# Seven products for more second weight units of five feed-forward networks, and one low part moved ahead of a gate product

## The chip, the cores and the metric

The kernel runs on one core of a Trainium2 chip. The metric is the device time of one execution in microseconds (us), median of several runs. TensorE is called PE in the profile, VectorE DVE, ScalarE ACT, GpSimd POOL, and the queue that loads the weights SP.

## The reference

A sequence of 512 tokens of width 1024 passes through a first model of two layers and one layer of a second model, all in fp32. Each layer of the first model has two feed-forward networks around a mixer, the second model one behind its mixer, five networks in all (numbered 0 to 4 here, as in the code):

```
x = x + 0.5 * swiglu(rmsnorm(x, g), w_in, w_out)      # networks 0 to 3
x = x + g2 * swiglu(modulate(rmsnorm(x), sh2, sc2), w_ffn_in, w_ffn_out)   # network 4
swiglu(h, w_in, w_out): a, b = split(h @ w_in); (silu(a) * b) @ w_out
```

The hidden width is 2816. `sh2`, `sc2` and four more vectors come from `mod = silu(c) @ w_ada + b_ada`, a product of two vectors with a matrix of 1024 x 6144.

## The kernel before

**Products.** Everything is feature-major: a tile holds 128 features by 512 tokens. Every fp32 operand is kept as a high and a low part, and a product is three matrix products (high by high, high by low, low by high; function `three`, lines 2605 to 2607). Weights come in units of 1024 x 256 (1 MB). The input side of a network has 22 units in 11 pairs: the first unit of pair i gives 256 columns of `a`, the second 256 columns of `b`. The output side (`residual`) has 12.

**Life of a unit.** SP loads it into `RAW[u % 2]` as soon as the low part of unit u - 2 is done. ACT writes the high part `WH` (line 604), once PE is through with unit u - 2. DVE writes the low part `WL` (line 1455). PE then does 48 matmuls of 512 columns: a plain unit.

**Seven products.** For units in `SEVEN` (first units of a pair) and `SEVEN_B` (second units), a unit is taken as a 2 x 2 block matrix, tokens likewise, and seven block products replace eight: 84 matmuls of 256 columns (`seven`). For that DVE does `raw_sums` (lines 1759 to 1769: the low parts of the plain blocks, and four sums of blocks in place), ACT the sums' high parts (line 792), DVE their low parts (`sums_low`, line 1776). Behind the unit, DVE puts the products together (`joined`, lines 1790 to 1798).

**Order of DVE's work.** It is written out by hand, and DVE takes it strictly in that order. Iteration i of `ffn_seven` is: `gated(i - 1)` (scaling of `b` and the gate product, lines 1728 to 1735; for a second unit of seven products it begins with `joined(i - 1, 1)`); the second unit's low part or its sums; `joined(i)`; `raw_sums(i + 1)`; `scaled_seven(i)` (line 1805); `sums_low(i + 1)`; and in networks 0 to 2 a half of `conditioning`. Iteration i begins, on the schedule, when PE begins the first unit of pair i.

**Conditioning.** Networks 0 to 2 ("carries") also compute `mod`, on DVE: 16 halves a network, each of 8 multiply-adds (lines 1611 and 1614). Every second half ends with a transpose and a reduction (lines 1620 and 1622, `turned_sums`). `ADA_IN` says behind which part of iteration i a half stands (second entry: at its end), `ADA_OUT` how many stand beside each output unit. The halves are taken in order, without and with the transpose in turn.

**What PE waits for.** Besides the parts of the weights, the first unit of pair i waits at its start for `a_ready`, which `scaled_seven(i - 1)` raises (networks 0 to 3; `silu_ready` in network 4). The second unit waits for `g_mul`, the gate product of pair i - 1:

```
pe.wait_ge(T["g_mul" if s else "a_ready" if N_NORM[FFN_NORM[n]] < N_LATE else "silu_ready"].sem, 22 * n + 2 * i)
```

In networks 0 to 3 ("late") the norm's factor `RINV` is applied behind the products, hence lines 1728, 1731 and 1805; network 4 has none of them.

Of the kernel before, what the change touches and what calls it, by code (L numbers as in the profile page):

```python
# [42 lines left out]
FFN_IN, FFN_OUT = 22, 12  # L43
# [40 lines left out]
def sb_slot(k):  # L84

    return int(SB_LOADS[k][0] == "qk") if k < len(SB_LOADS) else (k + 1) % 2
# [51 lines left out]

SEVEN = {0: range(3, 11), 1: range(2, 11), 2: range(2, 11), 3: range(2, 11), 4: range(2, 11)}

SEVEN_B = {3: (3, 5, 7, 9), 4: (2, 3, 5, 6, 8, 9)}

ADA_IN = {2: (0, 1), 3: (0, 1), 4: (0, 1), 5: (0, 1), 6: (0, 1), 7: (0, 1), 8: (0, 1), 9: (0, 1)}
ADA_OUT = {1: 1, 2: 1, 4: 1, 5: 1, 7: 1, 8: 1, 9: 1, 10: 1}

ONCE_DVE = ("zeros", "fold_ready", "mlb_in", "c_ready", "c_lo", "mod_ready", "ml_rows", "ml_bl")
ONCE_ACT = ("cond_ready", "fx_const", "c_hi", "sb_const", "crms", "ml_bh")
# [5 lines left out]
def build(nc, A):  # L153
    ctx = ExitStack()
    with ctx:
# [98 lines left out]
        def f32(ap):  # L254
            return ap.bitcast(F32)
# [151 lines left out]
        def sevens(n, upto):  # L407

            return sum(p < upto for p in SEVEN[n]) + sum(p < upto for p in SEVEN_B.get(n, ()))

        def units_upto(n, i, s=0):

            return sum(sevens(m, FFN_IN) for m in SEVEN if m < n) + sevens(n, i) + s * (i in SEVEN[n])
# [21 lines left out]
        def q_posts(n, i, step, s=0):  # L435

            return T["q_post"].sem, 4 * units_upto(n, i, s) + step
# [159 lines left out]
        def _(act):  # L597
# [171 lines left out]
            def ffn_seven(n, shift=None, lead=None, rest=None, aside=None):  # L769
# [36 lines left out]
                def first_product(i, s=0):  # L806

                    before = units_upto(n, i, s)
                    act.wait_ge(*q_prods(n, i, 0, s))
                    if before:  # L810
                        act.wait_ge(T["q_post"].sem, 4 * before - 3)
                    act.activation(WB[:, 0, :] if s else WK[:, 0, :], PS[:, first_bank(s), 0:SC], ACT.Copy).then_inc(*T["q_copy"].up())
# [33 lines left out]
                for i in range(1, FFN_IN // 2):  # L846
# [3 lines left out]
                    if i in SEVEN[n]:  # L850
                        first_product(i)
                    if i in SEVEN_B.get(n, ()):
                        sums_high(i, 1)
                    split(u0 + 2 * i + 2)
                    if i in SEVEN_B.get(n, ()):
                        first_product(i, 1)
# [593 lines left out]
        def _(dve):  # L1450
            st, sm = T["dve_step"], T["small"]

            def split_lo(slot, u):
                dve.wait_ge(T["w_hi"].sem, u + 1)
                dve.tensor_tensor(WL[slot][:, :], RAW[slot][:, :], f32(WH[slot][:, :]), ALU.subtract).then_inc(*T["w_lo"].up())  # L1455

            def split(u):
                if u == U_FOXF:
                    dve.wait_ge(T["w_hi"].sem, u + 1)
                    dve.tensor_tensor(FOXF_LO, FOXF_RAW, f32(FOXF_HI), ALU.subtract).then_inc(*T["w_lo"].up())  # L1460
                elif u < N_USED:
                    split_lo(sb_slot(u - U_SB) if U_SB <= u < U_SBO else u % 2, u)
# [236 lines left out]
            def ffn_seven(n, gain=None, shift=None, scale=0.5, lead=None, rest=None, aside=None):  # L1699
                u0, m_ = U_FFN[n], N_NORM[FFN_NORM[n]]  # L1700
# [20 lines left out]
                def gated(i):  # L1721
                    g, sil = GF[:, 2 * i:2 * i + 2, :], SIL7 if i in SEVEN[n] else SIL[:, :, :]
                    second = i in SEVEN_B.get(n, ())
                    if second:
                        joined(i, 1)
                        dve.wait_ge(*q_posts(n, i, 4, 1))
                        if late:
                            dve.tensor_tensor(g, g, over(g, RINV[:, :]), ALU.mult).then_inc(*T["g_scaled"].up(2))
                    dve.wait_ge(T["visit_done"].sem, u0 + 2 * i + 2)
                    for m in range(2 * (late and not second)):  # L1730
                        dve.tensor_tensor(GF[:, 2 * i + m, :], PS[:, 2 + m, :], RINV[:, :], ALU.mult).then_inc(*T["g_scaled"].up())
                    dve.wait_ge(T["silu_ready"].sem, 22 * n + 2 * i + 2)
                    if late:
                        dve.wait_ge(*T["g_scaled"].now())
                    dve.tensor_tensor(g, g if late or second else PS[:, 2:4, :], sil, ALU.mult).then_inc(T["g_mul"].sem, 2)
# [42 lines left out]
                def joined(i, s=0):  # L1778

                    near = PS[:, 2 * s, :].rearrange("p (h c) -> p h c", h=2)  # L1780
                    far = PS[:, 4 + 2 * s:6 + 2 * s, :].rearrange("p b (h c) -> p (b h) c", h=2)
                    dve.wait_ge(T["q_copy"].sem, units_upto(n, i, s) + 1)
                    dve.wait_ge(T["visit_done"].sem, u0 + 2 * i + s + 1)
                    dve.wait_ge(T["g_mul"].sem, 22 * n + 2 * i)
                    if units_upto(n, i, s):
                        dve.wait_ge(T["q_post"].sem, 4 * units_upto(n, i, s))
                    k = WB if s else WK
                    to = GF[:, 2 * i:2 * i + 2, :].rearrange("p m (a c) -> p (m a) c", a=2) if s else WK[:, 4:8, :]
                    if s:
                        dve.tensor_tensor(to[:, 0, :], near[:, 1, :], k[:, 0, :], ALU.add)  # L1790
                        dve.tensor_tensor(k[:, 1, :], near[:, 0, :], k[:, 0, :], ALU.add).then_inc(*T["q_post"].up())
                    else:
                        dve.tensor_tensor(WK[:, 1:5:3, :], near, over(near, WK[:, 0, :]), ALU.add).then_inc(*T["q_post"].up())
                    dve.wait_ge(*q_posts(n, i, 1, s))
                    dve.tensor_tensor(k[:, 2:4, :], far[:, 1:3, :], over(far[:, 1:3, :], k[:, 1, :]), ALU.add).then_inc(*T["q_post"].up())
                    dve.wait_ge(*q_posts(n, i, 2, s))
                    dve.tensor_tensor(to[:, 2:4, :], far[:, 0:2, :], over(far[:, 0:2, :], k[:, 3, :]), ALU.add).then_inc(*T["q_post"].up())
                    dve.tensor_tensor(to[:, 1, :], far[:, 3, :], k[:, 2, :], ALU.add).then_inc(*T["q_post"].up())
# [14 lines left out]
                carries = n < N_ADA // ADA_PER  # L1813
                taken = [2 * ADA_PER * n]

                def conditioned(count, bank):

                    for j in range(carries * count):
                        u, h = taken[0] // 2, taken[0] % 2
                        conditioning(u, h)  # L1820
                        if h:
                            if bank < 4:
                                dve.wait_ge(T["g_mul"].sem, 22 * n + 22)
                            turned_sums(u - ADA_PER * n + 1, ADA_PER * n - 1, bank)
                        taken[0] += 1

                def beside(c):
                    if c == 0:
                        gated(FFN_IN // 2 - 1)
                        low_g(8, 10)  # L1830
                    elif c == 1:
                        low_g(10, 11)
                    conditioned(ADA_OUT.get(c, 0), 3)
                    if carries and c == 11:
                        modulation(n, 3)
                    if aside:
                        aside(c)
# [18 lines left out]
                for i in range(1, FFN_IN // 2):  # L1856
                    gated(i - 1)
                    if i in SEVEN_B.get(n, ()):
                        raw_sums(i, 1)
                        sums_low(i, 1)  # L1860
                    else:
                        split(u0 + 2 * i + 1)
                    if i == 1 and not lead:
                        token_lows(0, 4)
                    conditioned(ADA_IN.get(i, (0, 0))[0], 7)
                    if i in SEVEN[n]:
                        joined(i)
                    else:
                        scaled(i)
                    if i + 1 in SEVEN[n]:  # L1870
                        raw_sums(i + 1)
                    if i == FFN_IN // 2 - 1:
                        split(u0 + 2 * i + 2)
                        low_g(0, 4)
                    if i in SEVEN[n]:
                        scaled_seven(i)
                    if i == 2 and lead:
                        token_lows(0, 4)
                    if i + 1 in SEVEN[n]:
                        sums_low(i + 1)  # L1880
                    elif i < FFN_IN // 2 - 1:
                        split(u0 + 2 * i + 2)
                    if i == 1 and lead:
                        token_sums()
                    conditioned(ADA_IN.get(i, (0, 0))[1], 7)
                low_g(4, 8)
                residual(RES[f"ffn{n}"], u0 + FFN_IN, 3, False, scale, ("mix0", "ffn2", "mix1", None, None)[n], beside)

# [362 lines left out]
            for q in range(SBH // 2):  # L2251
                ahead = [U_SB + k for k in SB_AHEAD[q]]
                n = 3 * q + 3 if q + 1 < SBH // 2 else None
# [89 lines left out]
            for k in range(V_RET):  # L2343
                name, i = B2_VISITS[k][1]
# [257 lines left out]
        def _(pe):  # L2602
# [193 lines left out]
            def ffn_seven(n, aside=None):  # L2796
# [9 lines left out]
                for i in range(FFN_IN // 2):  # L2806
                    for s in range(2):
# [3 lines left out]
                        if u < 2:  # L2811
                            continue
                        if i in (SEVEN_B.get(n, ()) if s else SEVEN[n]):
                            seven(n, i, s)
# [674 lines left out]
```

## Time and profile before

| | |
|---|---|
| median of 3 runs | 2766.44 us (2766.41 to 2766.52) |
| profiled execution | 2765.36 us, its span 2763.7 us |
| PE busy | 2742.6 us |
| DVE busy | 1892.0 us |
| ACT busy | 1182.6 us |

Busy time of PE says only that matmuls were under way. How long a unit takes is read from the starts of its first matmul and of the next unit's. Idle time in front of a matmul, with the engine that ended it, is what a wait costs.

### The profile page before, as it was taken

The page shows a single profiled execution, that of the slowest core. Times are in us where ns is not written, and L with a number is a line of the kernel's source. Part 1 is how long each engine was busy: PE and PEld are TensorE (multiplying, and loading weights), DVE is VectorE, ACT ScalarE, POOL GpSimd, SP SyncE. Part 2 cuts the span into 40 slices and gives each one's busy share as a digit, 9 for nine tenths or more (in the row PEclk, how much of TensorE's full clock was granted, in tenths as well). Part 3 has the DMA queues.
Part 4 walks back from the last instruction along what each step waited for, and adds up shares of the span by engine and source line. Part 5 has one row for each costly group of instructions (what it writes and reads, how often), then busy time and mean ns, then how long its engine had stood idle before and what let it go on. Part 6 is the DMA issues. An engine that isn't in the chain of part 4 may idle for free. (4 is left out here: it accounts for less than half of the span.)

```text
span 2763.7 us, 37768 instructions
## 1 busy us (share of the span) xinstructions
PE 2742.6 (99%) x15532; PEld 2371.2 (86%) x15532; DVE 1892.0 (68%) x2624; ACT 1182.6 (43%) x1431; POOL 39.4 (1%) x77
## 2 busy tenths in 40 slices
PE   9999999999999999999999999999999999999998
PEld 7898887789988899888877899988898988899988
DVE  6998666468895688965665688935555543688843
ACT  5333237453342433423555544524544432444432
POOL 0000000000000000000000000000000000000000
PEclk9999999999999999999999999999999999999999
DMA  4333342123334333343111333234322122223332
GB/s 163 115 130 131 133 139 64 47 99 120 125 122 145 127 110 119 127 139 129 57 51 62 107 104 106 97 107 156 110 78 70 47 77 100 71 104 107 108 107 77
DMA packets 69109, 289.25 MB, mean 105 GB/s; under 512 B 7680, under 2 KB 30336, under 8 KB 40528
## 3 DMA queue, kind: packets, MB, share of 16 engines
q1 hardware_dynamic: 60480, 257.18, 26.9%
q0 software_dynamic: 8032, 29.37, 3.3%
q8 instruction: 122, 2.00, 0.3%
q10 hardware_dynamic: 432, 0.36, 0.0%
q14 instruction: 43, 0.35, 0.0%
HBM read 284.78 MB, written 2.10 MB: 104 GB/s over the span
## 5 line engine op out<-in xcount | busy, mean ns | idle before, releaser
L604 ACT ACTIVATE sb_WH<-sb_RAW 128x2048 fp32r<-128x2048 f32 x238 | 455.4, 1913 | 732.4 <-PE PS L2607 731.7
L2605 PE MATMUL PS<-sb_HH,sb_WH 128*128 128x512 f32 (+1 forms) x2080 | 743.7, 358 | 5.3 <-DVE sb_HL L1474 1.9
L2606 PE MATMUL PS<-sb_HL,sb_WH 128*128 128x512 f32 (+1 forms) x2080 | 737.6, 355 | 0.0
L2607 PE MATMUL PS<-sb_HH,sb_WL 128*128 128x512 f32 (+1 forms) x2080 | 737.4, 355 | 0.0
L1455 DVE TENSOR_TENSOR sb_WL<-sb_RAW,sb_WH 128x2048 fp32r<-128x2048 f32 x185 | 423.2, 2287 | 329.1 <-ACT sb_WH L604 329.1
L2605 PEld LDWEIGHTS PS<-sb_HH,sb_WH 128*128 128x128 f32 x2080 | 393.2, 189 | 66.2 <-issue 3.6
L2607 PEld LDWEIGHTS PS<-sb_HH,sb_WL 128*128 128x128 f32 x2080 | 393.1, 189 | 55.5
L2606 PEld LDWEIGHTS PS<-sb_HL,sb_WH 128*128 128x128 f32 x2080 | 393.3, 189 | 55.2 <-issue 1.4
L2605 PE MATMUL PS<-glh_GHI,sb_WH 128*128 128x512 f32 (+1 forms) x924 | 350.8, 380 | 0.0
L2607 PE MATMUL PS<-glh_GHI,sb_WL 128*128 128x512 f32 (+1 forms) x924 | 350.2, 379 | 0.0
L2606 PE MATMUL PS<-glh_GLO,sb_WH 128*128 128x512 f32 (+1 forms) x924 | 350.1, 379 | 0.0
L2607 PEld LDWEIGHTS PS<-glh_GHI,sb_WL 128*128 128x128 f32 x924 | 173.8, 188 | 32.8
L2605 PEld LDWEIGHTS PS<-glh_GHI,sb_WH 128*128 128x128 f32 x924 | 173.8, 188 | 32.7
L2606 PEld LDWEIGHTS PS<-glh_GLO,sb_WH 128*128 128x128 f32 x924 | 173.8, 188 | 32.4
L2605 PE MATMUL PS<-sv_TH,sv_SH 128*128 128x256 f32 x648 | 183.4, 283 | 0.0
L2606 PE MATMUL PS<-sv_TL,sv_SH 128*128 128x256 f32 x648 | 183.4, 283 | 0.0
L2607 PE MATMUL PS<-sv_TH,sv_SL 128*128 128x256 f32 x648 | 183.4, 283 | 0.0
L792 ACT ACTIVATE sv_SH<-sb_RAW 128x512 fp32r<-128x512 f32 x162 | 102.6, 633 | 169.5 <-DVE sb_RAW L1762 142.7
L1614 DVE SCALAR_TENSOR_TENSOR ff_ACC<-ff_ADAW,sb_CS,ff_ACC 128x256 f32<-128x256 f32 x336 | 137.0, 478 | 2.3 <-DMA ff_ADAW<-in_w_ada 2.3
L2605 PE MATMUL PS<-sb_WH,sb_HH 128*128 128x256 f32 x448 | 131.7, 294 | 0.0
L2607 PE MATMUL PS<-sb_WH,sb_HL 128*128 128x256 f32 x448 | 126.8, 283 | 0.0
L2606 PE MATMUL PS<-sb_WL,sb_HH 128*128 128x256 f32 x448 | 126.7, 283 | 0.0
(455 smaller groups left out, 4125.0 us busy)
## 6 DMA issues: line engine op xcount, KB each, us to landing
sb_RAW<-in_weights SPq DMA_DIRECT2D x221, 1024.0 KB, 4.9
ff_ADAW<-in_w_ada POOLq DMA_DIRECT2D x48, 512.0 KB, 3.9
sb_RAW<-in_weights SPq DMA_DIRECT2D x39, 512.0 KB, 4.9
out_t<-sb_XT SPq DMA_DIRECT2D x8, 256.0 KB, 2.5
sb_XT<-in_x SPq DMA_DIRECT2D x3, 512.0 KB, 8.7
sb_RAW<-in_weights SPq DMA_DIRECT2D x4, 256.0 KB, 3.7
b_CT<-in_ctx POOLq DMA_DIRECT2D x1, 1024.0 KB, 7.6
hy_BD<-in_c_gates POOLq DMA_DIRECT2D x1, 512.0 KB, 3.3
```

What stands on the lines that cost most here:

```text
L604: act.activation(WH[slot][:, :], RAW[slot][:, :], ACT.Copy).then_inc(*T["w_hi"].up())
L792: act.activation(sum_high(u, q), sum_raw(u, q), ACT.Copy).then_inc(*T["q_hi"].up())
L1455: dve.tensor_tensor(WL[slot][:, :], RAW[slot][:, :], f32(WH[slot][:, :]), ALU.subtract).then_inc(*T["w_lo"].up())
L1614: ins = dve.scalar_tensor_tensor(ACC[:, j, :], w, c, ACC[:, j, :], ALU.mult, ALU.add)
L2605: pe.matmul(out, wh, xh, start=start, stop=False)
L2606: pe.matmul(out, wh, xl, start=False, stop=False)
L2607: return pe.matmul(out, wl, xh, start=False, stop=stop)
```

## The change

Second units by seven products become: pairs 6 and 9 in networks 0 to 2 (none before), pairs 3, 4, 6, 7, 9 in network 3 (3, 5, 7, 9 before), pairs 2 to 9 in network 4 (six of these before). That is 2 + 2 + 2 + 1 + 2 = 9 units more. In networks 0 to 2 the halves of conditioning at the ends of iterations 6 and 9 move beside output units 3 and 6. Where the second unit of pair i is one of seven products and that of pair i + 1 is not, the low part of the latter is now done between `joined(i, 1)` and the scaling and gate product of pair i, and no longer behind them. `conditioned` waits for the gate products that free the PSUM bank it transposes in.

```diff
-SEVEN_B = {3: (3, 5, 7, 9), 4: (2, 3, 5, 6, 8, 9)}
-
-ADA_IN = {2: (0, 1), 3: (0, 1), 4: (0, 1), 5: (0, 1), 6: (0, 1), 7: (0, 1), 8: (0, 1), 9: (0, 1)}
-ADA_OUT = {1: 1, 2: 1, 4: 1, 5: 1, 7: 1, 8: 1, 9: 1, 10: 1}
+SEVEN_B = {0: (6, 9), 1: (6, 9), 2: (6, 9), 3: (3, 4, 6, 7, 9), 4: (2, 3, 4, 5, 6, 7, 8, 9)}
+
+ADA_IN = {2: (0, 1), 3: (0, 1), 4: (0, 1), 5: (0, 1), 7: (0, 1), 8: (0, 1)}
+ADA_OUT = {1: 1, 2: 1, 3: 1, 4: 1, 5: 1, 6: 1, 7: 1, 8: 1, 9: 1, 10: 1}
...
                     if second:
                         joined(i, 1)
+                        if i < FFN_IN // 2 - 1 and i + 1 not in SEVEN_B[n]:
+                            split(u0 + 2 * i + 3)
                         dve.wait_ge(*q_posts(n, i, 4, 1))
...
-                def conditioned(count, bank):
+                def conditioned(count, bank, done):
...
                         if h:
-                            if bank < 4:
-                                dve.wait_ge(T["g_mul"].sem, 22 * n + 22)
+                            dve.wait_ge(T["g_mul"].sem, 22 * n + 2 * done)
                             turned_sums(u - ADA_PER * n + 1, ADA_PER * n - 1, bank)
...
-                    conditioned(ADA_OUT.get(c, 0), 3)
+                    conditioned(ADA_OUT.get(c, 0), 3, 11)
...
                     if i in SEVEN_B.get(n, ()):
                         raw_sums(i, 1)
                         sums_low(i, 1)
-                    else:
+                    elif i - 1 not in SEVEN_B.get(n, ()):
                         split(u0 + 2 * i + 1)
...
-                    conditioned(ADA_IN.get(i, (0, 0))[0], 7)
+                    conditioned(ADA_IN.get(i, (0, 0))[0], 7, i)
...
-                    conditioned(ADA_IN.get(i, (0, 0))[1], 7)
+                    conditioned(ADA_IN.get(i, (0, 0))[1], 7, i)
```

## Rows read from the trace of the kernel before

**Rows 1.** The page: busy time of the engines over the span.

```profile
PE 2742.6 (99%) x15532; PEld 2371.2 (86%) x15532; DVE 1892.0 (68%) x2624; ACT 1182.6 (43%) x1431; POOL 39.4 (1%) x77
```

**Rows 2.** What PE waited for, whole span: us in total, times, longest.

```profile
PE PS L2605 <- DVE sb_WL L1455: 2.7, 5, 1.2
```

**Rows 3.** Busy time by stretch; column 2 is the stretch's length.

```profile
160.39:170.46 10.07, 10.07 (x86) 10.07 (x84) 7.47 (x12) 2.19 (x2) 0.53 (x1) 1.00 0.57 185
170.46:181.37 10.91, 10.91 (x51) 9.02 (x50) 10.41 (x16) 5.60 (x7) 0.00 (x0) 1.00 0.17 71
1664.60:1674.68 10.08, 10.08 (x87) 10.08 (x86) 9.59 (x14) 5.65 (x8) 0.00 (x0) 1.00 0.30 106
```

**Rows 4.** PE's timeline: first matmul of pair 6, network 0.

```profile
139.41 0.28 PE L2605 MATMUL PS<-sb_HH,sb_WH 128*128 128x256 f32 x1
```

**Rows 5.** DVE's timeline, network 0, iteration 6 to `gated(6)`: start, length, instruction.

```profile
139.28 3.25 DVE L1614 SCALAR_TENSOR_TENSOR ff_ACC<-ff_ADAW,sb_CS,ff_ACC 128x256 f32<-128x256 f32 x8
...
143.93 1.28 DVE L1731 TENSOR_TENSOR gf_GF<-PS,sb_RINV 128x512 f32<-128x512 f32 x2
...
149.74 0.69 DVE L1793 TENSOR_TENSOR wk_WK<-PS,wk_WK 128x512 f32<-128x512 f32 x1 [0.96 <-PE PS L2607]
...
156.71 1.22 DVE L1805 TENSOR_TENSOR wk_WK<-wk_WK,sb_RINV 128x1024 f32<-128x1024 f32 x1
...
163.16 1.28 DVE L1731 TENSOR_TENSOR gf_GF<-PS,sb_RINV 128x512 f32<-128x512 f32 x2
```

**Rows 6.** DVE's timeline, network 3, iteration 5, whose second unit has seven products.

```profile
1654.72 1.29 DVE L1731 TENSOR_TENSOR gf_GF<-PS,sb_RINV 128x512 f32<-128x512 f32 x2 [0.25 <-PE PS L2607]
...
1657.29 0.68 DVE L1759 TENSOR_TENSOR sb_WL<-sb_RAW,sb_WH 128x512 fp32r<-128x512 f32 x1
...
1661.88 1.89 DVE L1776 TENSOR_TENSOR sv_SL<-sb_RAW,sv_SH 128x512 fp32r<-128x512 f32 x3
...
1664.85 0.69 DVE L1793 TENSOR_TENSOR wk_WK<-PS,wk_WK 128x512 f32<-128x512 f32 x1 [0.48 <-issue]
...
1667.24 0.68 DVE L1759 TENSOR_TENSOR sb_WL<-sb_RAW,sb_WH 128x512 fp32r<-128x512 f32 x1
...
1671.83 1.22 DVE L1805 TENSOR_TENSOR wk_WK<-wk_WK,sb_RINV 128x1024 f32<-128x1024 f32 x1
```

**Rows 7.** PE's timeline: first matmul of pair 4, network 3.

```profile
1633.54 0.28 PE L2605 MATMUL PS<-sb_HH,sb_WH 128*128 128x256 f32 x1
```

**Rows 8.** DVE's timeline beside it: `joined(3, 1)`, scaling, behind the gate product the low part.

```profile
1634.23 0.42 DVE L1790 TENSOR_TENSOR gf_GF<-PS,gw_WB 128x256 f32<-128x256 f32 x1
...
1636.86 1.23 DVE L1728 TENSOR_TENSOR gf_GF<-gf_GF,sb_RINV 128x1024 f32<-128x1024 f32 x1
...
1639.37 2.29 DVE L1455 TENSOR_TENSOR sb_WL<-sb_RAW,sb_WH 128x2048 fp32r<-128x2048 f32 x1
```

**Rows 9.** PE's timeline at a wait: the first two matmuls behind it.

```profile
86.43 0.50 PE L2605 MATMUL PS<-sb_HH,sb_WH 128*128 128x512 f32 x1 [0.44 <-DVE sb_WL L1455]
86.76 0.39 PE L2606 MATMUL PS<-sb_HL,sb_WH 128*128 128x512 f32 x1
```

**Rows 10.** DVE's timeline: the low part that ended that wait.

```profile
84.09 2.28 DVE L1455 TENSOR_TENSOR sb_WL<-sb_RAW,sb_WH 128x2048 fp32r<-128x2048 f32 x1
```

**Rows 11.** DVE's timeline, network 4, pairs 3 and 4: first instruction of `joined(2, 1)`, of `joined(3, 1)`.

```profile
2469.78 0.42 DVE L1790 TENSOR_TENSOR gf_GF<-PS,gw_WB 128x256 f32<-128x256 f32 x1 [0.61 <-issue]
...
2489.94 0.42 DVE L1790 TENSOR_TENSOR gf_GF<-PS,gw_WB 128x256 f32<-128x256 f32 x1
```

**Rows 12.** DVE's timeline, network 1, output side: idle time ahead of a low part.

```profile
856.05 2.29 DVE L1455 TENSOR_TENSOR sb_WL<-sb_RAW,sb_WH 128x2048 fp32r<-128x2048 f32 x1 [4.22 <-ACT sb_WH L604]
```

**Rows 13.** ACT's timeline: the high part of a unit, network 0, pair 6.

```profile
139.66 1.91 ACT L604 ACTIVATE sb_WH<-sb_RAW 128x2048 fp32r<-128x2048 f32 x1 [1.53 <-PE PS L2607]
```

**Rows 14.** The page: weight loads, KB each, us to landing.

```profile
sb_RAW<-in_weights SPq DMA_DIRECT2D x221, 1024.0 KB, 4.9
```

**Rows 15.** The page: matmuls on the sums, which only units of seven products have.

```profile
L2605 PE MATMUL PS<-sv_TH,sv_SH 128*128 128x256 f32 x648 | 183.4, 283 | 0.0
```

## The prediction, written before the changed kernel was run

> **What bounds the kernel now.** I read the page first: PE is busy nearly all of the span [rows 1]. Busy matmuls need not be dense, so I read the waits of PE next. The longest group of them is 2.7 us in all [rows 2], and in the three units looked at closely (both of pair 7 in network 0, the second of pair 5 in network 3) PE is busy from end to end [rows 3]. Matmuls set the end. Then I took the length of a unit from PE's starts: a plain unit takes 10.91 us, one of seven products 10.07 behind a plain one and 10.08 behind another of its kind [rows 3]. So a unit changed over is worth 0.83 us, as long as its parts are there in time. Whether they are is not to be seen from DVE's 68%, a mean over stages. It has to be read in DVE's timeline against PE's starts, at the iterations that change.
>
> **How late DVE is, networks 0 to 2.** Call A the start of pair 6 on PE, 139.41 [rows 4]. DVE is then still at the half of conditioning that ends iteration 5, one with a transpose, and begins `gated(5)` at 143.93, so 4.52 us late [rows 5]. This costs nothing today, for a plain second unit leaves idle time: DVE waits 0.96 us for PE ahead of `joined(6)` at 149.74, and `scaled_seven(6)` ends at 157.93, some 2.5 us ahead of PE's next pair at 160.39 [rows 3, 5]. The lateness alternates: behind iteration 6, whose half (number 4, from 0) has no transpose, `gated(6)` begins at 163.16, 2.77 behind PE's 160.39 [rows 3, 5]. Changed, halves 0 to 3 stay in iterations 2 to 5, and 4 and 5 fall to 7 and 8. So both pair 6 and pair 9 begin behind a half with a transpose, 4.52 late. The half taken out of iteration 6 comes behind the piece that PE waits for, and does not help it.
>
> **What iteration 6 takes then.** Network 3 has such an iteration already, without conditioning [rows 6]. Its pieces, from start to start: gating of a plain second unit 2.57 (1654.72 to 1657.29), `raw_sums` for the second unit 4.59 (to 1661.88), `sums_low` four instructions 0.60 apart, 2.40, `joined` 2.39 (1664.85 to 1667.24), `raw_sums` for the next pair 4.59 (to 1671.83), `scaled_seven` 1.22. Together 17.76. I leave out its 0.48 of idle time ahead of `joined`, since a late DVE finds PE done. So `scaled_seven(6)` ends at A + 4.52 + 17.76 = A + 22.28. PE gets to pair 7 at A + 10.07 + 10.08 = A + 20.15 and waits there for `a_ready`: 2.13 us. The row of an existing wait gives what comes on top: PE starts 0.06 behind the end of the low part (84.09 + 2.28 = 86.37, against 86.43), and its first two starts are 0.33 apart where 0.23 is usual (10.91 / 48), 0.10 more [rows 9, 10]. That makes 2.29 a time. Pair 9 is the same, ahead of pair 10. Three networks, two places: 6 x 2.29 = 13.7 us lost.
>
> **Network 3.** A second unit behind another (pairs 4 and 7) is new here. At pair 4 DVE begins `joined(3, 1)` 0.69 late (1634.23 against 1633.54) and needs 5.14 to the end of gating (to 1639.37) [rows 7, 8]. Then come 4.59 + 2.40 + 2.39 + 4.59 + 1.22 = 15.19, so `scaled_seven(4)` ends at 0.69 + 5.14 + 15.19 = 21.02. PE is ready at 2 x 10.08 = 20.16: 0.86 + 0.16 = 1.02 of waiting, twice, 2.0 us. Today, with a plain neighbour, the same instruction ends at 1671.83 + 1.22 = 1673.05, 1.63 ahead of PE's start at 1674.68 [rows 3, 6].
>
> **Network 4** needs no scaling by `RINV`. A round of DVE with second unit behind second unit takes 2489.94 - 2469.78 = 20.16 [rows 11], just what PE takes for it. So lateness doesn't grow over eight such pairs. Nothing is lost; if each round lost 0.1, the 0.8 would still lie inside the 1.6 us and more that the parts are early.
>
> **The moved low part.** In iteration 7 DVE finishes `sums_low(7)` about 2.26 behind PE's late start (call it B = A + 22.34), then `joined(6, 1)` 2.63, the low part 2.2, scaling and gate product 2.51 [rows 8]. The product ends at about B + 9.7, and PE wants it at B + 10.07, for pair 7's second unit. So the move costs nothing, by a margin of 0.4. The low part, done at B + 7.1, has 3 us. Its high part is there: ACT writes it in 1.91 [rows 13] behind two silus, by B + 3.1. Its load, issued when the sums' last low part is done (A + 14.2), lands 4.9 later [rows 14], ahead of ACT's turn at A + 23.5. Within pair 6, the first of the sums' low parts ends at A + 4.52 + 2.57 + 4.59 + 0.68 = A + 12.36, and PE wants it 24 x 0.12 = 2.88 behind its unit's start, A + 12.95. It fits by 0.6. Bounds for these two: nothing, or half a us if DVE slips.
>
> **Conditioning beside output units 3 and 6.** A half with its transpose takes 143.93 - 139.28 = 4.65; the idle time ahead of a low part there is 4.22 [rows 5, 12]. At worst a low part is 0.4 later. It ends some 4 us into a unit of 8 us or more, so PE doesn't see it. POOL issues its load when the half before is done, an output unit earlier. The new wait in `conditioned` is for gate products that DVE itself has issued before: nothing. Cost 0; without the cover it would be 6 halves, some 24 us, which nothing here suggests.
>
> **Two rules against the rows.** The Trainium skill, "VectorE: DVE Perf Modes", Mode 1× (REGULAR), gives one result a cycle at 0.96 GHz for fp32 with two tensors. The 24 instructions from `gated(5)` to `scaled_seven(6)` write 14,080 elements a partition, 14.7 us by that rate alone, hence A + 19.2 and no wait at all. The same page's section on the TRN2 errata has a fixed time per instruction on top, and the rows side with that: 17.76 for the same work [rows 6].
>
> **The sum.** Matmuls -9 x 0.83 = -7.5, networks 0 to 2 +13.7, network 3 +2.0, in all +8.2 us. The profiled execution of 2765.36 (span 2763.7) becomes 2773.6 (span 2771.9). The median shown is 1.08 above that execution: 2774.6, 0.30% slower. A measurement of this kernel tells about 0.2% (5.5 us) from no change.
>
> **Rivals.**
> - *No wait: TensorE alone decides.* Every part comes in time, and all nine units pay: 2766.4 - 7.5 = 2758.9. This decides if DVE's queue in iteration 6 is 2.13 us shorter than I sum it, or starts 2.4 late and not 4.5. For it: PE sees no such wait today, and DVE has 32% idle. Against it: the 17.76 consists of measured pieces. The Trainium skill, "Perfetto Trace Analysis", Identifying the Most-Contended Engine, would have the engine of highest occupancy improved, here PE at 99% against 68%, which is this rival. Chance 10%.
> - *The halves fall otherwise.* If the iteration ahead of pairs 6 and 9 ended with a half without transpose, lateness would be 2.77 [rows 5], the wait 0.38 + 0.16 = 0.54, and the sum 6 x 0.54 + 2.0 - 7.5 = -2.3: 2764.1, no measurable change. The count of halves in the code speaks against it. 8%.
> - *A second wait, for the gate product.* If DVE falls 0.9 behind in the iteration after (margin 0.4), PE waits 0.5 ahead of the second unit of pairs 7 and 10, and of pairs 5 and 8 in network 3: eight places, +4: 2778.6. 12%.
> - *Network 3 fits after all.* It has to gain 0.86 of 20.16, for instance out of the 0.1 us steps between dependent instructions: 2772.6. 8%.
> - *Forecast:* eight waits for `a_ready`, 2774.6, with 2772 to 2777 as its own range (0.3 us a wait either way, 8 x 0.3 = 2.4). 62%.
>
> **Range and chances.** 2769.5 to 2779.5 takes in the forecast, the second wait, and network 3 fitting with waits 0.3 shorter (2772.6 - 2.4 = 2770.2); the first two rivals are left out, 18%. Slower by over 0.2% are the forecast, the second wait, and most of network 3 fitting: 80%. Within 0.2%: the second rival and the rest, 10%. Faster: 10%.
>
> **What the changed profile would show.** Matmuls on the sums x756 (54 units become 63, 12 each) where x648 stood [rows 15]. Waits of PE for line 1805: eight, six of some 2 us and two of some 0.9, perhaps 0.2 less each in the profile's count, which begins at a matmul's modelled end. `gated(5)` and `gated(8)` 4.5 behind PE's pair in networks 0 to 2. No wait in network 4. The granted clock stays at 1.00 as in today's stretches [rows 3]. Wrong would be: no wait for line 1805, waits for the gate product, or low parts late in the output side.

## The result: 0.5% slower, and the profile after

The changed kernel takes 2779.73 us (median of 5 runs, 2779.53 to 2782.88) where the kernel before takes 2766.45 (5 runs, 2766.41 to 2766.66) on the same chip: a ratio of 1.0052, with a 95% interval of 1.0040 to 1.0063. The forecast was 2774.6, with a range up to 2779.5. The sign was right and the loss was too small: 0.30% forecast, 0.48% measured.

The page of the changed kernel, busy time and then the group of matmuls on the sums (busy us, mean ns, idle time before them), which answer to [rows 1] and [rows 15]:

```profile
PE 2740.7 (99%) x15856; PEld 2385.5 (86%) x15856; DVE 1953.1 (70%) x2743; ACT 1208.0 (43%) x1476; POOL 39.3 (1%) x77
...
L2606 PE MATMUL PS<-sv_TH,sv_SH 128*128 128x256 f32 x756 | 213.9, 283 | 0.0
```

PE is busy for only 1.9 us less than before, though nine units were to save 7.5, and the span is 14.3 us longer (2778.0 against 2763.7), so idle time grew by 16.2. The idle time is new waits, and the busy time holds matmuls that ran slowly, as the rows below show. First the waits of PE, line 1807 being the scaling by `RINV` that was line 1805 (us in total, times, longest):

```profile
PE PS L2606 <- DVE wk_WK L1807: 15.3, 8, 2.5
PE PS L2606 <- DVE sb_HL L1474: 2.7, 3, 1.1
PE PS L2606 <- DVE sb_WL L1455: 2.7, 5, 1.2
```

The first row is new and has eight waits, the number forecast. The second came to 1.9 in the kernel before; all of it lies in the first 75 us, in work that the change doesn't touch. The third, the low parts, is as in [rows 2]. None is for the gate product.

Then the stages themselves. Each row below is one network's input side, from the first matmul of its first unit of seven products to the first matmul of its first output unit; column 2 is the length, and the granted clock is the number behind POOL. First the kernel before:

```profile
75.75:244.31 168.55, 168.11 (x1057) 152.74 (x1056) 152.94 (x225) 66.48 (x75) 4.24 (x8) 1.00 0.38 132
624.22:813.04 188.82, 188.82 (x1189) 171.77 (x1188) 165.12 (x239) 74.27 (x84) 4.24 (x8) 1.00 0.37 129
977.21:1166.03 188.82, 188.82 (x1189) 171.77 (x1188) 165.11 (x239) 74.27 (x84) 4.24 (x8) 1.00 0.37 129
1592.40:1777.94 185.54, 185.54 (x1333) 176.07 (x1332) 163.67 (x219) 84.13 (x104) 0.00 (x0) 1.00 0.31 109
2449.37:2633.27 183.90, 183.90 (x1405) 178.22 (x1404) 157.83 (x225) 90.98 (x115) 0.00 (x0) 1.00 0.31 109
```

The same five stretches of the changed kernel:

```profile
76.11:249.42 173.31, 168.21 (x1129) 156.29 (x1128) 159.09 (x233) 72.09 (x85) 3.17 (x6) 0.99 0.35 122
629.34:822.71 193.37, 189.05 (x1261) 175.45 (x1260) 171.28 (x247) 79.85 (x94) 3.17 (x6) 0.99 0.34 120
986.88:1180.66 193.78, 189.11 (x1261) 175.52 (x1260) 171.29 (x247) 79.85 (x94) 3.17 (x6) 0.99 0.34 120
1607.02:1793.84 186.81, 185.16 (x1369) 177.25 (x1368) 170.09 (x232) 87.28 (x109) 0.00 (x0) 1.00 0.30 108
2465.26:2647.52 182.26, 182.26 (x1477) 180.37 (x1476) 170.95 (x253) 96.71 (x125) 0.00 (x0) 1.00 0.30 110
```

The differences are +4.76, +4.55, +4.96, +1.27 and -1.64, together +13.9 of the 14.3 us; another 0.35 (75.75 against 76.11) lies ahead of the first stretch, in that same untouched work, whose length varies by 0.7 between the profiled executions of all kernels here. Networks 3 and 4 did what was forecast (2.04 - 0.83 = +1.21, and 2 x -0.83 = -1.66). Networks 0 to 2 were forecast at 13.7 - 6 x 0.83 = +8.7 and came to +14.3. And their granted clock reads 0.99, where the forecast had it stay at 1.00.

DVE's timeline in network 0, iteration 6 (start, length), to set against [rows 5] and the pieces of [rows 6]:

```profile
144.34 1.28 DVE L1733 TENSOR_TENSOR gf_GF<-PS,sb_RINV 128x512 f32<-128x512 f32 x2
...
146.90 0.68 DVE L1761 TENSOR_TENSOR sb_WL<-sb_RAW,sb_WH 128x512 fp32r<-128x512 f32 x1
...
151.48 1.89 DVE L1778 TENSOR_TENSOR sv_SL<-sb_RAW,sv_SH 128x512 fp32r<-128x512 f32 x3
...
153.89 0.68 DVE L1795 TENSOR_TENSOR wk_WK<-PS,wk_WK 128x512 f32<-128x512 f32 x1
...
156.28 0.68 DVE L1761 TENSOR_TENSOR sb_WL<-sb_RAW,sb_WH 128x512 fp32r<-128x512 f32 x1
...
160.86 1.22 DVE L1807 TENSOR_TENSOR wk_WK<-wk_WK,sb_RINV 128x1024 f32<-128x1024 f32 x1
```

From `gated(5)` to the end of `scaled_seven(6)` it is 162.08 - 144.34 = 17.74, against 17.76 summed in advance. PE's timeline at the first wait and at the second:

```profile
162.22 0.35 PE L2606 MATMUL PS<-sb_HH,sb_WH 128*128 128x256 f32 x1 [2.16 <-DVE wk_WK L1807]
162.41 0.28 PE L2607 MATMUL PS<-sb_HL,sb_WH 128*128 128x256 f32 x1
162.53 0.28 PE L2608 MATMUL PS<-sb_HH,sb_WL 128*128 128x256 f32 x1
...
227.07 0.55 PE L2606 MATMUL PS<-sb_HH,sb_WH 128*128 128x256 f32 x1 [2.51 <-DVE wk_WK L1807]
227.42 0.42 PE L2607 MATMUL PS<-sb_HL,sb_WH 128*128 128x256 f32 x1
227.63 0.41 PE L2608 MATMUL PS<-sb_HH,sb_WL 128*128 128x256 f32 x1
```

Behind the first wait the matmuls follow each other at the usual 0.12 us. Behind the second they are 0.21 apart. The windows around both show why (the clock is the number behind POOL's):

```profile
159.90:162.22 2.32, 0.16 (x3) 0.03 (x1) 2.29 (x4) 1.56 (x4) 0.00 (x0) 1.00 0.00 0
162.22:166.50 4.28, 4.28 (x36) 4.28 (x37) 4.21 (x8) 3.23 (x4) 0.00 (x0) 1.00 0.18 50
224.30:227.07 2.77, 0.26 (x4) 0.09 (x2) 2.66 (x4) 2.01 (x4) 0.00 (x0) 0.92 0.01 3
227.07:229.20 2.13, 2.13 (x10) 2.13 (x11) 2.13 (x4) 2.13 (x3) 0.00 (x0) 0.50 0.00 0
229.20:231.30 2.10, 2.10 (x16) 2.10 (x16) 2.03 (x5) 1.09 (x2) 0.00 (x0) 0.81 0.40 82
231.30:234.50 3.20, 3.20 (x29) 3.20 (x28) 3.20 (x4) 0.00 (x0) 0.00 (x0) 1.00 0.65 274
```

By the second restart the granted clock had fallen to 0.50, that is from 2.4 to 1.2 GHz; by 231.30 it was back at 1.00. Of the six long waits three are followed by this, one in each of networks 0 to 2 (those ending at 227.07, 800.24 and 1093.62). The two waits of network 3, 0.82 us each, are not.

That allows an account of networks 0 to 2. What a wait costs is taken from PE's starts: from the last one ahead of it to the first one behind it (159.78 to 162.22, 2.44), less the 0.12 of an undisturbed pair of starts, plus the 0.07 by which the next start is late. Four waits cost 2.39 and two 2.74, together 15.04. The stage of two such waits without a slow clock would be +3.14 or +3.49, the two units gained (-1.64) taken off. What is left of +4.76, +4.55 and +4.96 is 1.27, 1.41 and 1.47, together 4.15, and I put it down to the three stretches at 1.2 GHz. So far that is only a remainder; experiments a and d test it.

### The profile page after: what moved, and what is told of

Same layout as the page of the kernel before. It is cut to its first block and busy times, and to the rows that moved or that the text cites. A ratio compares the mean times of both kernels' runs of the same rounds, so it can differ in the third digit from the quotient of the medians.

```text
span 2778.0 us, 38671 instructions
## 1 busy us (share of the span) xinstructions
PE 2740.7 (99%) x15856; PEld 2385.5 (86%) x15856; DVE 1953.1 (70%) x2743; ACT 1208.0 (43%) x1476; POOL 39.3 (1%) x77
## 5 line engine op out<-in xcount | busy, mean ns | idle before, releaser
L2606 PE MATMUL PS<-sb_HH,sb_WH 128*128 128x512 f32 (+1 forms) x2044 | 720.9, 353 | 21.5 <-DVE wk_WK L1807 15.3
L2607 PE MATMUL PS<-sb_HL,sb_WH 128*128 128x512 f32 (+1 forms) x2044 | 713.9, 349 | 0.0
L2608 PE MATMUL PS<-sb_HH,sb_WL 128*128 128x512 f32 (+1 forms) x2044 | 713.7, 349 | 0.0
L1455 DVE TENSOR_TENSOR sb_WL<-sb_RAW,sb_WH 128x2048 fp32r<-128x2048 f32 x176 | 402.5, 2287 | 299.4 <-ACT sb_WH L604 299.4
L2608 PE MATMUL PS<-sv_TH,sv_SL 128*128 128x256 f32 x756 | 214.0, 283 | 0.0
L2607 PE MATMUL PS<-sv_TL,sv_SH 128*128 128x256 f32 x756 | 213.9, 283 | 0.0
L2606 PE MATMUL PS<-sv_TH,sv_SH 128*128 128x256 f32 x756 | 213.9, 283 | 0.0
L2606 PEld LDWEIGHTS PS<-sv_TH,sv_SH 128*128 128x128 f32 x756 | 145.2, 192 | 0.0
L2607 PEld LDWEIGHTS PS<-sv_TL,sv_SH 128*128 128x128 f32 x756 | 145.2, 192 | 0.0
L2608 PEld LDWEIGHTS PS<-sv_TH,sv_SL 128*128 128x128 f32 x756 | 145.2, 192 | 0.0
```

Source lines behind the costliest of these rows:

```text
L2606: pe.matmul(out, wh, xh, start=start, stop=False)
L2607: pe.matmul(out, wh, xl, start=False, stop=False)
L2608: return pe.matmul(out, wl, xh, start=False, stop=stop)
```

## The experiments

Stage differences below are formed as in the two tables above, each from the experiment's own profiled execution, against the kernel before, networks 0 to 4 in order. Medians are against the runs of the kernel before on the same chip.

### One part at a time: networks 0 to 2, network 3, network 4

**a_nets012** has the change in networks 0 to 2 alone, **b_net3** in network 3 alone, **c_net4** in network 4 alone (b and c with the old `ADA_IN` and `ADA_OUT`):

```
a:  SEVEN_B = {0: (6, 9), 1: (6, 9), 2: (6, 9), 3: (3, 5, 7, 9), 4: (2, 3, 5, 6, 8, 9)}
b:  SEVEN_B = {3: (3, 4, 6, 7, 9), 4: (2, 3, 5, 6, 8, 9)}
c:  SEVEN_B = {3: (3, 5, 7, 9), 4: (2, 3, 4, 5, 6, 7, 8, 9)}
```

> The change in networks 0 to 2 alone; networks 3 and 4 have their pairs of before. Theory (DVE's queue is late, PE waits for scaled_seven, and behind some of these waits the granted clock falls to 0.50 for a while): six waits, of 2.3 to 2.7 us, and falls of the clock behind some of them, 2766.5 + 4.8 + 4.6 + 5.0 = 2780 to 2781, scattered by 1 us and more from run to run. Rival A (the waits alone, as in the prediction): 6 x (2.29 - 0.83) = +8.8, 2775.2. Rival B (the loss is in networks 3 and 4, by what they share with the rest of the kernel): under 2770.

> The change in network 3 alone. Theory: two waits of 1.0 us (0.82 in the profile's count) and one unit gained, +1.3, 2767.7, and no fall of the clock, the waits being short. Rival B: more than +3.

> The change in network 4 alone: two units more by seven products. Theory: DVE's round fits exactly into PE's, no wait, -1.66, 2764.8. Rival C (a longer run of seven products lets the clock fall by itself): the granted clock falls in network 4 and the time is 2766 or more. Rival D (DVE falls behind by 0.1 us a round and more): a wait in pairs 8 to 10.

Measured: a 2781.62 us (2778.62 to 2783.19), b 2766.59 (11 runs, 2766.35 to 2768.35), c 2764.91 (11 runs, 2763.38 to 2765.33), where the kernel before takes 2766.57. Ratios 1.0059 (1.0045 to 1.0073), 1.0005 (0.9996 to 1.0014), 0.9995 (0.9986 to 1.0004). The stages add up without touching each other: a +3.53, +4.61, +5.01, 0, 0; b only network 3, +1.31; c only network 4, -1.64. The waits of PE, first a, then b:

```profile
PE PS L2606 <- DVE wk_WK L1807: 13.7, 6, 2.5
```

```profile
PE PS L2606 <- DVE wk_WK L1807: 1.7, 2, 0.8
```

c has no wait for this line: eight pairs of two units of seven products each stand behind one another there, and DVE keeps up. The loss is in networks 0 to 2, with 1.3 more in network 3, and network 4 gains 1.6. The medians of b and c alone don't show the last two: the runs of the kernel before fall into two groups on this chip, around 2765.1 and 2766.7, and so do those of b (2766.5 and 2768.2) and c (2763.5 and 2765.0). Group against group b is 1.5 slower and c 1.6 to 1.7 faster. And a has a slow clock behind only two of its six waits, in networks 1 and 2, where it falls some 0.4 and 0.8 us after PE is back at work, not before; the same two waits of network 0 without one make +3.53 where the whole change had +4.76. That prices one fall at 1.2 us by a comparison of two kernels alike in this stage.

### The wait filled with matmuls

**d_filled** is the whole change, and PE, before it waits for line 1807 behind pairs 6 and 9 of networks 0 to 2, runs 18 more matmuls of 256 columns. They compute nothing: they write a bank that the next unit overwrites from its start.

```
+ if n < 3 and s == 0 and i - 1 in SEVEN_B.get(n, ()):
+     pe.wait_ge(*q_posts(n, i - 1, 4))
+     for k in range(18):
+         pe.matmul(out(1, 0), weights[0][0][0][:, k % 4, :], x[0][0][0][:, k % 4, :], start=True, stop=True)
```

> The whole change, and 18 more matmuls of 256 columns (2.16 us) ahead of the first unit of pairs 7 and 10 in networks 0 to 2, into a bank that is overwritten; they fill the time in which PE waited. DVE's queue is the same. Theory: the clock stays at 1.00 in networks 0 to 2, the waits shrink to 0.2 to 0.6 us, and only the lost clock comes back, three falls of 1.4 us: 2775.4, and the runs lie within 0.5 us of each other. Rival A: idling costs nothing beyond its length; 2779.7 as before, or more. Rival C: the falls stay, 2779 or more.

Measured: 2776.67 (2774.72 to 2776.81), ratio 1.0037 (1.0023 to 1.0050); stages +3.37, +3.01, +3.36, +1.31, -1.64. The expectation had 2775.4 and a spread of 0.5 us; the spread is 2.1, and the profiled execution (2776.70) has one slow stretch outside these networks, worth about 1.6, which the last section describes. DVE's work is the same as in the whole change, and PE does 108 matmuls more, yet each of the three stages is 1.4 to 1.6 us shorter than with the whole change as it stands. Its windows, the filling and what follows it, in network 0 behind pair 6:

```profile
159.76:161.99 2.23, 2.23 (x21) 2.12 (x19) 2.20 (x4) 1.47 (x4) 0.00 (x0) 1.00 0.00 0
161.99:166.50 4.51, 4.51 (x38) 4.51 (x38) 4.44 (x9) 3.32 (x4) 0.00 (x0) 1.00 0.21 42
```

No stretch of networks 0 to 2 is at 1.2 GHz any more. One profiled execution without a fall could be chance, but the slowest of d's five runs (2776.81) is 2.7 us below the fastest of the whole change (2779.53). So the slow clock comes from PE's idle time and not from the work behind it, and it costs 4.2 to 4.5 us over the three networks. What stays, +9.7 in these stages, is DVE's lateness, against +8.7 in the forecast. Filling a wait is no cure: it removes a third of the loss in these networks.

### Which lateness: the halves of conditioning

**e_no_half** takes the half with a transpose out ahead of pairs 6 and 9 (halves behind pairs 2, 3, 4, 7; two at once behind output units 6 and 9). **f_short_half** leaves a half there without transpose, which is the second rival's case, with one doubled output unit. **j_short_half2** is f with no doubled unit.

```
e:  ADA_IN  = {2: (0, 1), 3: (0, 1), 4: (0, 1), 7: (0, 1)}
e:  ADA_OUT = {1: 1, 2: 1, 3: 1, 4: 1, 5: 1, 6: 2, 7: 1, 8: 1, 9: 2, 10: 1}
f:  ADA_IN  = {2: (0, 1), 3: (0, 1), 5: (0, 1), 7: (0, 1), 8: (0, 1)}
f:  ADA_OUT = {1: 1, 2: 1, 3: 1, 4: 1, 5: 1, 6: 2, 7: 1, 8: 1, 9: 1, 10: 1}
j:  ADA_IN  = {2: (0, 1), 3: (0, 1), 5: (0, 1), 7: (0, 1), 8: (0, 1)}
j:  ADA_OUT = {0: 1, 1: 1, 2: 1, 3: 1, 4: 1, 5: 1, 6: 1, 7: 1, 8: 1, 9: 1, 10: 1}
```

> The whole change, but no half of conditioning at the end of iterations 5 and 8 (nor 6 and 9) of networks 0 to 2; the four halves stand beside the output units, 12 of 16. Theory (lateness at the start of pairs 6 and 9 makes the wait): gating begins 0.2 us behind PE and not 4.5, scaled_seven ends 1.6 ahead of PE, no wait and no fall of the clock in networks 0 to 2; -5.0 there, network 3 +1.3, network 4 -1.6: 2761.2. Rival E (two units of seven products in a row overload DVE by themselves): waits stay at over 1 us. Rival F (the halves are only moved, and delay the output side): waits for low parts there.

> The whole change, but iterations 5 and 8 of networks 0 to 2 end with a half without transpose (none at the end of iteration 4, one more beside the output): lateness 2.77 and not 4.52. Theory: six waits of 2.77 + 17.76 + 0.15 - 20.15 = 0.53, 0.07 more in the first matmul, too short for a fall of the clock: -1.4 in networks 0 to 2, +1.3, -1.6, in all 2764.8. Rival: the clock falls behind short waits as well, three falls, 2769.

> As f_short_half (lateness 2.77 and not 4.52 at pairs 6 and 9), with the eleven halves one beside each output unit 0 to 10 and none doubled. Theory (f_short_half lost its gain to a doubled half, whose weights load only once the half before is done): input sides 168.0, 188.3, 188.3 again, no wait in the output sides; 2766.5 + 3 x -0.51 + 1.3 - 1.6 = 2764.7. Rival: eleven halves are too many for the output side wherever they stand; waits for low parts again, 2770 and more.

Measured: e 2797.60 (2796.71 to 2798.46), ratio 1.0114 (1.0098 to 1.0129); f 2779.28 (2778.47 to 2780.92), 1.0049 (1.0035 to 1.0063); j 2764.95 (11 runs, 2763.76 to 2765.69), 0.9997 (0.9988 to 1.0006). In the input sides all three did what the theory of lateness says: e -1.64 in each of networks 0 to 2 and no wait at all, f and j -0.5 with six waits of 0.34 or 0.35. PE's timeline of j at the first of them, where 2.16 stood:

```profile
160.52 0.36 PE L2606 MATMUL PS<-sb_HH,sb_WH 128*128 128x256 f32 x1 [0.35 <-DVE wk_WK L1807]
```

A delay of 0.63 less 0.12, and 0.07: 0.58 a wait, where the prediction's second rival had 0.54. What e and f lost, they lost elsewhere. The waits of PE in e, then in f:

```profile
PE PS L2716 <- DVE ff_ADAR L1622: 26.3, 3, 8.9
PE PS L2606 <- DVE sb_WL L1455: 5.6, 11, 1.2
```

```profile
PE PS L2606 <- DVE sb_WL L1455: 12.2, 11, 1.7
...
PE PS L2716 <- DVE ff_ADAR L1622: 3.5, 3, 1.5
```

Line 2716 is the matmul on the last half of conditioning, at the end of the output side; line 1455 are the low parts of output units. DVE's timeline of e where a doubled unit begins its second half:

```profile
318.70 0.62 DVE L1611 TENSOR_SCALAR ff_ACC<-ff_ADAW,sb_CS 128x256 f32<-128x256 f32 x2 [3.10 <-DMA ff_ADAW<-in_w_ada]
319.23 2.46 DVE L1614 SCALAR_TENSOR_TENSOR ff_ACC<-ff_ADAW,sb_CS,ff_ACC 128x256 f32<-128x256 f32 x6
321.61 2.28 DVE L1455 TENSOR_TENSOR sb_WL<-sb_RAW,sb_WH 128x2048 fp32r<-128x2048 f32 x1
```

There is one buffer for the halves' weights, and its next load starts when the half before has been read. Two halves in a row put 3.10 us of waiting for a DMA into DVE's queue, and the low part of the output unit behind it. I had costed this at nothing in the expectations of e and f (2761.2 and 2764.8), and that was wrong. j, in which no unit has two halves, shows it: the same input side as f, and a median 14 us shorter. Not all that e lost is waiting: from the middle of each of its three waits of 8.7 to 8.9 us until some us behind it the granted clock is at 0.50 too (0.51 over 361 to 371 us in network 0, where the wait ends at 365.08). **h_both**, e with network 3 as before (`3: (3, 5, 7, 9)`), has e's fault in it too:

> The version that the theory points to: as e_no_half, with network 3's second units as before (3, 5, 7, 9). -5.0 in networks 0 to 2, -1.6 in network 4: 2759.9, faster than the kernel before by 0.24%. Rival: no faster than e_no_half.

It took 2797.37 (2796.78 to 2800.56), ratio 1.0113 (1.0098 to 1.0129), with stages of -1.64, -1.64, -1.64, 0 and -1.64 where 2759.9 was expected: the gains of four networks are there at once, and all of them are lost again in the output sides.

### Two units in a row, or late ones: pair 9 left plain

**k_pair6** changes only pair 6 in networks 0 to 2, and moves the half with a transpose away from it:

```
SEVEN_B = {0: (6,), 1: (6,), 2: (6,), 3: (3, 4, 6, 7, 9), 4: (2, 3, 4, 5, 6, 7, 8, 9)}
ADA_IN = {2: (0, 1), 3: (0, 1), 4: (0, 1), 7: (0, 1), 8: (0, 1), 9: (0, 1)}
```

> The whole change without pair 9 in networks 0 to 2, whose halves stand behind iterations 2, 3, 4, 7, 8 and 9; so pair 6 begins behind no half, and the output side is that of the whole change. Theory (lateness makes the wait): no wait for scaled_seven in networks 0 to 2, input sides 0.83 shorter than before, 167.7, 188.0, 188.0; 2766.5 - 2.5 + 1.3 - 1.6 = 2763.7. Rival E (two units of seven products in a row are too much): waits at pair 7.

Measured: 2763.24 (11 runs, 2762.46 to 2764.27) against 2765.20, ratio 0.9991 (0.9982 to 1.0000); stages -0.80, -0.82, -0.82, +1.32, -1.64. A unit of seven products behind another of its kind keeps its whole 0.83 as long as DVE comes to it in time. It is the lateness that made the wait, not the neighbourhood.

### The order of DVE's work, and the moved low part

**g_scaled_first** scales pair i before it forms the sums of pair i + 1; **i_low_behind** undoes the move of the next unit's low part.

```
g:  + if i in SEVEN_B.get(n, ()):
g:  +     scaled_seven(i)
    ... (ahead of raw_sums(i + 1); the later call only where i is not in SEVEN_B)
i:  - if i < FFN_IN // 2 - 1 and i + 1 not in SEVEN_B[n]:
i:  -     split(u0 + 2 * i + 3)
i:  - elif i - 1 not in SEVEN_B.get(n, ()):
i:  + else:
```

> The whole change, with scaled_seven(i) ahead of raw_sums(i + 1) in iterations whose second unit has seven products; DVE's work is the same. Theory (the queue of the two pairs is too long, wherever the wait stands): no wait for scaled_seven, but one for the gate product ahead of the second unit of pairs 7 and 10, of 1.75 + 0.2 us, and of pairs 5 and 8 in network 3, 0.6 + 0.2: 2776 to 2777 with as many falls of the clock, 2773 with none. Rival G (only the order is bad: a ready instruction stands behind others): no waits, 2760.

> The whole change with its second part undone: the next unit's low part stands behind the gate product again. Theory (the order there is free): the low part ends 9.7 us behind PE's start of pair 7 and is wanted at 10.07, no new wait; 2779 to 2781 as the whole change. Rival H (the moved low part is what helps or harms): off by more than 3 us.

g takes 2773.01 (9 runs, 2772.67 to 2774.53) against 2766.35, ratio 1.0028 (1.0018 to 1.0037); stages +2.84, +2.48, +2.83, +1.01, -1.64. PE waits in other places: the waits of PE, and its timeline at one of them.

```profile
PE PS L2608 <- DVE gf_GF L1737: 10.9, 8, 1.6
```

```profile
171.96 0.47 PE L2608 MATMUL PS<-sb_HH,sb_WH 128*128 128x512 f32 x1 [1.59 <-DVE gf_GF L1737]
172.27 0.40 PE L2609 MATMUL PS<-sb_HL,sb_WH 128*128 128x512 f32 x1
```

Taking 4.6 us of sums out of the way of the scaling doesn't save 4.6 us, for the sums, the low parts and the gate product still come in one queue, and the gate product of the same pair is now what comes last. Half a stage's change plus 0.82 (the unit gained, as measured) is what one such place costs: 2.24, 2.06 and 2.24 on average in networks 0 to 2, where the waits of the whole change cost 2.39 or 2.74. So 0.3 us a place is saved, and the falls of the clock: none of these waits of 1.6 us is followed by one. This answers the third rival, a second wait for the gate product. It isn't there in the changed kernel, but it stands right behind the first wait and appears as soon as that is taken away.

i takes 2780.94 (2778.09 to 2781.30) against 2765.20, ratio 1.0054 (1.0040 to 1.0068), with stages of +3.50, +4.53, +4.99, +1.31, -1.64, which are a's and b's and c's within 0.1. The moved low part is worth nothing, either way, as forecast.

### A version that beats both

**l_better** puts together what held: j's halves, g's order, network 3 as before, network 4 with eight.

```
SEVEN_B = {0: (6, 9), 1: (6, 9), 2: (6, 9), 3: (3, 5, 7, 9), 4: (2, 3, 4, 5, 6, 7, 8, 9)}
ADA_IN  = {2: (0, 1), 3: (0, 1), 5: (0, 1), 7: (0, 1), 8: (0, 1)}
ADA_OUT = {0: 1, 1: 1, 2: 1, 3: 1, 4: 1, 5: 1, 6: 1, 7: 1, 8: 1, 9: 1, 10: 1}
(and scaled_seven(i) ahead of raw_sums(i + 1) where i is in SEVEN_B)
```

> j_short_half2 with scaled_seven ahead of raw_sums where the second unit has seven products, and network 3 as before. Theory: with the order of g_scaled_first the limit is the gate product, 1.6 to 1.75 late at lateness 4.52, so 0 at 2.77; both units a network pay in full: 6 x -0.83 - 1.6 = -6.6, 2759.9, faster than the kernel before. Rival: the waits for the gate product stay above 0.3 us.

Measured: 2760.79 (11 runs, 2760.49 to 2762.29) against 2765.20 (27 runs, 2764.85 to 2766.94), ratio 0.9984 (0.9975 to 0.9993); stages -1.12, -1.15, -1.11, 0.00, -1.64. The first of them as a window, then PE's starts at the second of two places in it that are not full:

```profile
76.02:243.45 167.43, 166.95 (x1130) 155.01 (x1128) 155.09 (x223) 71.88 (x85) 2.65 (x5) 1.00 0.35 123
```

```profile
232.19 0.28 PE L2610 MATMUL PS<-sv_TH,sb_WL 128*128 128x256 f32 x1
232.49 0.47 PE L2608 MATMUL PS<-sb_HH,sb_WH 128*128 128x512 f32 x1
232.80 0.39 PE L2609 MATMUL PS<-sb_HL,sb_WH 128*128 128x512 f32 x1
```

Between 232.19 and 232.49 there are 0.30 where 0.12 is usual, and 0.08 more at the next start: 0.26 us ahead of the second unit of pair 10, too small for the view of waits. The same 0.30 stands between 169.80 and 170.10, ahead of the second unit of pair 7. Two such places are the 0.5 a network by which it missed -1.64; they lie where g waits for the gate product. It is a gain of 0.16%: small, but all eleven runs lie below all 27 of the kernel before. Eight units more are done by seven products, and what lets them count is DVE's schedule, in a kernel in which PE and not DVE is the busiest engine.

## Why the prediction was off, step by step

**Matmuls, -9 x 0.83.** Right. Network 4 alone is -1.64 for two units, k's single units are worth 0.80 to 0.82.

**How late DVE is, 4.52.** Right for four of six waits: `gated(5)` begins at 144.34, and PE's first matmul of pair 6, at 139.41 in [rows 4], is at 139.75 here, which makes it 4.59. In the other two (pair 9 of network 0, pair 6 of network 2) DVE comes 0.35 later: its half was read off the one case of [rows 5], and elsewhere the transposition starts 0.45 behind the last multiply-add instead of 0.10. DVE's timeline in network 0, in the half ahead of pair 9:

```profile
206.89 0.48 DVE L1614 SCALAR_TENSOR_TENSOR ff_ACC<-ff_ADAW,sb_CS,ff_ACC 128x256 f32<-128x256 f32 x1
207.82 0.73 DVE L1620 STREAM_TRANSPOSE PS<-ff_ACC 128x512 f32<-128x512 f32 x1 [0.46 <-DVE ff_ACC L1614]
```

**What iteration 6 takes, 17.76.** Right: 17.74. That e without the half has no wait, f and j with the short half wait 0.58, and k has none, shows that this lateness and this sum are the cause of the waits. The 14.7 that the prediction set against this sum is refuted with it.

**The price of a wait, 2.13 + 0.16 = 2.29.** A little small. PE starts 0.14 behind the end of line 1807 (162.22 against 160.86 + 1.22 = 162.08) and not 0.06, which was borrowed from another instruction's row; with 0.07 for the first start it is 2.39. Six waits are 15.04 where 13.7 was written, network 3 2.12 where 2.04 was. 1.4 of the error together, a term of the sum that was sized too small.

**"The granted clock stays at 1.00 as in today's stretches."** This is the step that failed, and the largest part of the error: 4.15 of the 5.7 us in the stages. The waits were priced as pure time, start to start, by a row of an existing wait of 0.44 us, behind which the clock doesn't fall, and neither the sum nor the range had a term for a fall. Behind waits of 2.2 to 2.5 us it fell in 7 of 18 cases (the whole change, a and i), and each fall costs 1.2 to 1.5 us more. The mechanism of the forecast (late scaling) held, and its price of a wait left this out. d shows the cause by removing it. How many of the six waits are followed by a fall differs from run to run, so the exact size of the miss is partly chance; that the term was missing is not. The Trainium skill, "TensorE: Matmul & The Clock Gate", Why this matters for your kernels, warns of idle gaps of TensorE in the middle of a kernel. The figure it gives there is longer than any wait of the changed kernel's scaling; the trace shows falls behind shorter ones, of 2.16 and 2.51 us, in three of six, so the measurement decides.

**From the profiled execution to the median, 1.08.** This helped the forecast by luck. It was added because the kernel before was profiled in a run 1.08 below its median; the changed kernel's profiled execution (2779.66) is at its median. Between profiled executions the forecast was 2773.6, and the miss is 6.1 us, not 5.1.

**Network 3.** Right: waits of 1.06, twice, and a net loss of 1.3, which b measures alone and the undone version in l gives back. **Network 4.** Right, no wait. **The moved low part, conditioning beside output units 3 and 6.** Right: nothing, by i and by the waits of the output side, which are the same as before. But the ease with which e and f spoilt that side shows that its cover is thin: one half to a unit is free, two in one unit of each network cost some 15 us in f (12.9 slower, with 1.9 gained in the input sides), and two in two units some 36 in e (31.2 slower, with 5 gained).

**The rivals.** No wait is refuted by the row of eight waits; it would have been right for the input sides of networks 0 to 2 with e's halves. It was put beside a rule that goes by the busiest engine, with PE's 99%. By its weight loads, 86% [rows 1], PE is ahead of DVE's 68% as well, and relieving it made the kernel slower all the same. The halves falling otherwise is refuted for this change and built as j, which measures what it said: no measurable change (0.9997). The second wait for the gate product isn't there, and g shows how near it is. That network 3 fits is refuted by its two waits.

## What to carry to other kernels

An engine that is busy 70% of the time, as DVE is here, can set the end if the work it must do between two deadlines comes late to them. Sum its queue piece by piece from one deadline to the next, and look for the item that can be moved to another round, minding the single buffer that feeds it. Price a new wait of TensorE of about 2 us and more with the chance of a stretch at half clock behind it, here 1.2 to 1.5 us in 7 of 18 cases; behind waits of 1.7 us and less none was seen here. Before a saving is spread over all places, try one place of each kind: here network 4's two units paid in full as they were, pair 6 in three networks once its half was moved, and network 3's one unit more in no run that had it.

## What the runs showed that was not expected

**The clock falls behind some waits and not behind equal ones.** In the changed kernel it fell behind waits of 2.51, 2.16 and 2.51 us and not behind 2.16, 2.16 and 2.16. In a it fell behind two of six of the same lengths, in i behind two of six. So the same program comes in different times: a's runs lie between 2778.62 and 2783.19, and their mean granted clock goes down from 0.998 to 0.996 as the time goes up, while those of b, c and j, without these waits, spread over 2.0 us or less. No fall was seen in any of the fourteen profiled executions behind a wait of 1.7 us or less: g's six of 1.6, f's for low parts of up to 1.7, one of 1.7 for `sb_RINV` that every kernel has, j's of 0.35 and those of 0.8 in network 3. What decides among equal waits was not tried.

**The kernel before has such a place too.** Its medians beside these kernels are 2766.35 to 2766.57 in three sets of runs and 2765.20 in a fourth, and its profiled execution 2765.36. All fourteen profiled executions have a wait of PE of 2.1 us for `mk_KEYS`, in code that no version changes. In four of them (d, f, h, k) a stretch at 0.50 lies at it, and there the way from the input side of network 3 to that of network 4 is 1.5 to 1.6 us longer than in the kernel before (672.9 to 673.1 against 671.4); in the other ten, before among them, there is none. d's window there, clock 0.66 over 5 us:

```profile
2140.00:2145.00 5.00, 4.29 (x23) 4.29 (x24) 1.04 (x5) 0.39 (x1) 0.00 (x0) 0.66 0.61 210
```

That the two groups of times of the kernel before, 1.4 to 1.6 us apart, are this stretch absent or present is argued, not shown: only one execution of it was profiled.
